# Moving the sample-attention steps and two vector-engine orders inside a two-layer hybrid decoder trunk

**Profile.** How to read it: one execution, slowest core, us unless ns; L and a number is a source line. 1 busy time by engine, 2 the same in 40 slices (tenths; PEclk the granted TensorE clock), 3 DMA queues, 4 the chain that set the end, 5 groups by cost and what they waited for, 6 DMA issues and landing times.

```text
span 2286.1 us, 35544 instructions
## 1 busy us (share of the span) xinstructions
PE 2183.1 (95%) x14132; PEld 1985.6 (87%) x14132; DVE 1653.5 (72%) x2018; ACT 980.4 (43%) x1773; POOL 825.8 (36%) x444
## 2 busy tenths in 40 slices
PE   7999999799999999999999999979999999999996
PEld 7997677799999998888799877769999999988885
DVE  1477767777788876787636687677778778767676
ACT  3226755444434434343322276454434443443332
POOL 1115255454455450320311242545455545311311
PEclk9999999899999999999999999999999999999998
DMA  5313166122332326666552122641232233375762
GB/s 158 86 36 78 40 189 192 47 67 77 88 86 60 86 73 217 224 217 208 168 140 48 50 49 93 177 147 52 81 86 73 72 88 86 96 253 184 240 217 92
DMA packets 208765, 269.74 MB, mean 118 GB/s; under 512 B 31952, under 2 KB 167376, under 8 KB 208528
## 3 DMA queue, kind: packets, MB, share of 16 engines
q1 hardware_dynamic: 208600, 267.46, 39.0%
HBM read 217.65 MB, written 46.13 MB: 115 GB/s over the span
## 4 chain that ended last, share of the span: by engine, by line
PE 79%; DVE 14%; ACT 4%; issue 2%; POOL 1%; DMA 0%; SPq 0%; ACTq 0%; DVEq 0%; POOLq 0%
PE ps L2080 40%; PE ps L1799 18%; PE ps L1764 9%; PE ps L2019 5%; DVE bnst L1260 1%; PE ps L1824 1%; DVE rl L1439 1%; PE ps L1903 1%; DVE rzc L1246 1%; PE ps L1929 1%; PE ps L1882 1%; DVE cb L1512 1%; PE ps L1918 1%; DVE Sb L1558 1%; PE ps L1828 1%
## 5 line engine op out<-in xcount | busy, mean ns | idle before, releaser
L2080 PE MATMUL ps<-bt,bh 128*128 128x272 f32 x3520 | 588.5, 290 | 19.4 <-issue 15.5
L2080 PEld LDWEIGHTS ps<-bt,bh 128*128 128x128 f32 x3520 | 502.2, 190 | 20.3 <-issue 20.3
L946 ACT ACTIVATE bh<-wblk 128x512 fp32r<-128x512 f32 x308 | 183.4, 623 | 487.9 <-POOL wblk L753 249.3
L2080 PE MATMUL ps<-bt,bl 128*128 128x272 f32 x1760 | 366.4, 290 | 0.0
L2080 PEld LDWEIGHTS ps<-bt,bl 128*128 128x128 f32 x1760 | 277.1, 190 | 0.0
L741 POOL TENSOR_TENSOR bl<-wblk,bh 128x512 fp32r<-128x512 f32 x98 | 164.6, 1683 | 297.5 <-ACT bh L946 297.5
L1799 PE MATMUL ps<-rh,ah 128*128 128x512 f32 x792 | 245.5, 391 | 5.8 <-DVE ah L1450 5.2
L1799 PE MATMUL ps<-rl,ah 128*128 128x512 f32 x792 | 244.1, 389 | 0.0
L2080 PE MATMUL ps<-ba,bh 128*128 128x272 f32 x1408 | 233.7, 288 | 1.7 <-POOL bl L741 1.7
L1439 DVE TENSOR_TENSOR rl<-wrow,rh 128x1024 fp32r<-128x1024 f32 x132 | 191.3, 1451 | 42.7 <-ACT rh L1002 42.2
L1363 DVE TENSOR_TENSOR bl<-wblk,bh 128x512 fp32r<-128x512 f32 x210 | 171.8, 851 | 62.2 <-ACT bh L946 62.2
(11 more groups left out here) (216 smaller groups left out, 4029.2 us busy)
## 6 DMA issues: line engine op xcount, KB each, us to landing
wrow<-in_w_down SPq DMA_DIRECT2D x132, 512.0 KB, 4.7
wblk<-in_w_up SPq DMA_DIRECT2D x88, 512.0 KB, 5.3
a_scr<-hg SPq DMA_DIRECT2D x44, 552.0 KB, 3.5
araw<-a_scr SPq DMA_DIRECT2D x88, 192.0 KB, 4.2
wrow<-in_w_out SPq DMA_DIRECT2D x48, 256.0 KB, 5.1
wrow<-in_w_out SPq DMA_DIRECT2D x24, 512.0 KB, 4.2
wraw<-in_w_in SPq DMA_DIRECT2D x10, 1024.0 KB, 6.0
z_scr<-rzc SPq DMA_DIRECT2D x16, 512.0 KB, 5.0
```

The costliest lines, as they stand in the source:

```text
L946: act.activation(bh[b][:], block_of(f, b), ACT.Copy).then_inc(S["u_hi"], 1)
L2080: e = nc.tensor.matmul(out[:, n, :], lhs, rhs[:, HW_ // 2 * n:HW_ // 2 * n + HW_ // 2], start=(k == 0 and m == 0), stop=(k == HK - 1 and m ...
```

**Old kernel.**

- median of 3 runs: 2288.24 us (2287.8 to 2288.93)
- profiled execution: 2287.8 us, span 2286.1 us
- TensorE matmul busy: 2183.1 us (95%)
- TensorE weight load busy: 1985.6 us (87%)
- VectorE busy: 1653.5 us (72%)
- ScalarE busy: 980.4 us (43%)
- GpSimd busy: 825.8 us (36%)
- chain that ended last: PE 79%, DVE 14%, ACT 4%, issue 2%

**Task.**

```python
h = x @ w_in                                   # columns: z_u, z_v, q, k, v
f = W_s @ LN(gelu(z_v)) + b                    # per 128-token chunk, W_s lower-triangular
attn = sink_attention(rotary(q), rotary(k), v) # window 128; the samples attend to a cache of 128 keys and to their own 8
mix = concat(gelu(z_u) * f, attn) @ w_out
x = LN(ALPHA * x + mix)
up = x @ w_up                                  # 1024 -> 2 * 2816
y = (gelu(conv3(up[gate])) * conv3(up[up])) @ w_down
x = LN(ALPHA * x + y)
```

**Change tried.** In ScalarE's queue `m_hi(l, 5)` moves from `kk == 6` to `kk == 7`, which is behind `hi_out` of unit 8. In VectorE's queue `m_lo(l, 4)` moves from ahead of the samples' score masking to behind the maximum chain. For `f == 0` of the up projection the joins u3, c22 and c21 move from ahead of `block_lo` of S2 and S1 to behind them, c21 last, as for every other `f`. In TensorE's queue the samples' scores move from behind `kk == 3` to behind `kk == 2`, the turned scores from behind `kk == 5` to behind `kk == 4`, and the values from behind tile 0 of the group to behind `kk == 5`.

```diff
@@ -1144,6 +1144,7 @@
                             act.wait_ge(S["s_pe"], 5 * l + 5)
                             act.activation(hT[:, T_Q:T_Q + 4, SEQ:T], ps[:, 6, 0:4 * NS].rearrange("p (j q) -> p j q", q=NS), ACT.Copy)\
                                 .then_inc(S["s_act"], 1)
+                        elif g == 0 and kk == 7:
                             m_hi(l, 5)
                         c = KD * g + kk
                         if c + 2 < OUTU:
@@ -1628,7 +1629,6 @@
                 dve.tensor_copy(kcT[:, :, 0:P], ps[:, 6:8, :].rearrange("p b (j s) -> p (b j) s", s=P)).then_inc(sd, 1)
                 m_lo(l, 2)
                 m_lo(l, 3)
-                m_lo(l, 4)
 
                 dve.wait_ge(S["s_pe"], 5 * l + 3)
                 src = ps[:, 6:8, :].rearrange("p b (g k) -> p (b g) k", k=256)
@@ -1644,6 +1644,7 @@
                                          op0=ALU.mult, op1=ALU.min).then_inc(sd, 1)
                 s_after(10)
                 dve.tensor_tensor(sst[:, 2, :], sst[:, 1, :], sinkp[:].to_broadcast([P, 4]), ALU.add).then_inc(sd, 1)
+                m_lo(l, 4)
                 dve.wait_ge(S["s_act"], 2 * l + 1)
                 dve.tensor_tensor(sst[:, 5, :], sst[:, 3, :], sst[:, 4, :], ALU.add).then_inc(sd, 1)
                 s_after(12)
@@ -1691,10 +1692,6 @@
                     joined(l, f, "v")
                     if f:
                         product(l, f - 1)
-                    else:
-
-                        for out in ("u3", "c22", "c21"):
-                            joined(l, f, out)
                     if not last:
                         block_lo(l, f + 1, B_S2)
                         block_lo(l, f + 1, B_S1)
@@ -1704,13 +1701,11 @@
                         rows_copy(l, f - 1)
                     if f >= RB and f % RB == 1:
                         rows_evac(l, f // RB - 1)
-                    if f:
-                        joined(l, f, "u3")
-                        joined(l, f, "c22")
+                    joined(l, f, "u3")
+                    joined(l, f, "c22")
                     if last:
                         act_lo(l, 1)
-                    if f:
-                        joined(l, f, "c21")
+                    joined(l, f, "c21")
                     if not last:
                         block_lo(l, f + 1, B_22)
                     else:
@@ -2001,7 +1996,7 @@
                                                  start=False, stop=(b == DB - 1))
                     e.then_inc(sp_, 1)
 
-                samp = {0: samp_turn, 1: samp_turn2, 3: samp_scores, 5: samp_turned}
+                samp = {0: samp_turn, 1: samp_turn2, 2: samp_scores, 4: samp_turned, 5: samp_values}
 
 
                 def out_hi(c):
@@ -2059,8 +2054,6 @@
                         if i < 2:
                             out_part(g, i, KD - 2, 0, out_lo(KD * g + KD - 2))
                         out_part(g, i, KD - 1, 0, out_lo(KD * g + KD - 1), stop=True).then_inc(S["c_done"], 1)
-                        if g == 0 and i == 0:
-                            samp_values()
 
 
                 b11 = [(ba[:, k, :], ba[:, 8 + k, :]) for k in range(HK)]
```

**After the run.** Run time went up by 1.1%.

The changed kernel takes 2314.25 us (2310.83 to 2319.25) against 2288.59 us for the kernel before: a ratio of 1.0108, 95% interval 1.0089 to 1.0128, so 1.1% slower. The profiled execution took 2311.23 us with a span of 2309.5 us, 23.4 us more than the span before.

A forecast was written before the change was run, and what follows sets the result against it. TensorE was taken to bound both stages, so only idle time between its matmuls counted. Output projection 5 + 5 us over two layers and up projection 2 + 1 us made 13 us more, 2301 us, range 2293 to 2307.

The forecast's parts named there:

- the turned scores: Output projection, each layer: the third subtraction delays sum and scaling, TensorE waits 2.7 us against 2.06; loss about 2.4 us.
- the late operand piece: Output projection, each layer: ScalarE's last piece behind unit 8's high part delays group 1's first transposes by 2.5 us.
- The early scores: Output projection, each layer: TensorE reaches the scores one unit earlier and stands about 1.7 us for the kcT copy.
- The late joins: Up projection: bank for the next feature block's first product free about 2 us late in layer 0; 1 us summed for layer 1.
- The rival for faster: Output projection: TensorE's 2.06 us wait vanishes in both layers, tile 1 follows tile 0 at once; 2284 us; chance of faster 0.1.

**Why the prediction was wrong.**

It had the direction and the places of the loss right, and the sizes wrong: it foretold 2301 us (2293 to 2307), 13 us more; the measured time was 2314.25 us, 25.7 us more. Of its three terms the two in the output projection were too small: 2.4 us a layer for the turned scores against 4.0 and a lower clock behind it, and 2.5 us a layer for the late operand piece against 5.0.

**The main cause.** Two lines, moved in queues that are worked off in strict order, make TensorE wait in the output projection of each layer. (1) VectorE's subtraction for the third operand piece, now behind the samples' maxima, holds back GpSimd's subtraction for the next weight rows, and that one then holds the two short VectorE operations that TensorE is waiting for. With this subtraction moved behind the whole sample chain, the time fell to 2305.26 us, and the stretch from the end of the attention to feature block 1 was 10.76 us shorter over both layers. (2) ScalarE's copy of the samples' operand piece, now behind a copy that must wait for TensorE, holds VectorE's queue, and with it the sum that frees the banks of the next group. With this one line put back the time was 2303.06 us and the stretch 10.05 us shorter; moved alone in the kernel before, it cost 11.2 us. Both together gave 2291.41 us, a ratio of 1.0000 (0.9991 to 1.0010) to the kernel before, and a stretch 21.15 us shorter, of the 23.66 us that the change had added to it.

**The early scores.** The prediction let TensorE wait 1.7 us for the copy of the cached keys. It waited 1.67 and 1.66 us. Right.

**The turned scores.** This is the failed step. The prediction charged a wait of 2.7 us ahead of the turned scores and a net loss of 2.4 us a layer. The wait was 4.25 and 4.31 us, and the step came 31.07 us into the stretch, hardly earlier than before (31.36), with a unit of 18 matmuls (4.25 us) still to be done: a loss of 4.25 - 0.29 = 4.0 us. What failed is the length and the role of the third subtraction. It was taken as 5.4 us (3/5 of a row of three) and as what the addition waits for directly. It ran 3.35 us, to 302.10 us, and so was hidden behind ScalarE's exponentials, which ended at 302.2 us. What cost time was what it set off: the 4-element addition took 2.13 us instead of 0.16, and the scaling 2.85 instead of 0.96, together 3.9 us. With the subtraction out of the way the same operations took 0.17 and 0.96 us, and the wait was 0.40 us. The row of before held a meeting itself: the third subtraction took 5.53 us there beside a GpSimd subtraction, and 3.34 and 3.35 us at its later places.

The Trainium skill, SBUF — State Buffer, section "SBUF: two separate sides", says that VectorE and GpSimd share a port pair, and that whoever has it keeps it for a whole instruction while the other is blocked; an operation of VectorE with two SBUF inputs needs it, against a GpSimd operation that reads SBUF. The traces agree: a GpSimd subtraction that alone takes 2.40 us spanned 5.05 us when VectorE's had started first, the addition ended 0.02 us and the scaling 0.8 us behind the end of a GpSimd subtraction, and the reciprocal with one input took 0.18 us throughout.

**The late operand piece.** The prediction foresaw this chain of waits, at 2.5 us a layer, which is half of what it cost. TensorE waited 2.94 us and then 0.91 or 0.58 us, none of which was there before, and the first transposes of group 1 came 10.35 us behind the group's first matmul; with the line put back it was 4.98. The term measures 5.0 us a layer, 10.05 us in both. The prediction left out two parts of it: VectorE's small subtraction met GpSimd there too (2.44 us against 0.64), and the clock was lower afterwards (0.62 of full from 328 to 337 us).

**The clock.** The prediction charged nothing for it. After the wait of 4.25 us the granted clock was 0.50 of full, the 1.2 GHz level, from 307 to 312 us, and the next twelve matmuls took 4.65 us; with the wait down to 0.40 us the clock stayed at 1.00, 2.4 GHz, and they took 3.04. A wait near 2 us may or may not have this price. In the kernel before, TensorE waited 2.06 us ahead of the turned scores in layer 0 and 2.05 us in layer 1, and the same eight matmuls behind them took:

```profile
307.19 3.53 PE L2019 MATMUL ps<-rh,mrow 128*128 128x512 f32 x8
...
1435.60 2.12 PE L2019 MATMUL ps<-rh,mrow 128*128 128x512 f32 x8
```

The granted clock was 0.61 from 306 to 310 us in the first case and 1.00 in the second.

**The late joins.** Foretold: 2 us in layer 0 and about 1 in layer 1. TensorE waited 1.92 and 2.2 us ahead of feature block 1; with the joins put back the stretch was 3.03 us shorter. Right in size. Whether later feature blocks make up for part of it, the times cannot tell at this size.

**The rival for faster** (the wait ahead of the turned scores vanishes because the chain starts a unit earlier and the third subtraction is shorter than assumed, 2284 us) has a true half. The subtraction was shorter, 3.35 us, and where neither meeting of VectorE and GpSimd happens that wait is 0.40 us against 2.06 before. But with both lines mended the kernel is as fast as before, not faster: it still has TensorE's wait for the scores, 2.44 and 1.62 us in the two layers, and the late joins. Whether the early steps would gain anything with the joins put back as well was not run.

**What to carry to other kernels.**

When a step is moved one unit earlier in TensorE's queue, list for each other engine what stands directly ahead of the operation that it now waits for, and what that waits for in turn; an operation behind a copy that needs TensorE's release inherits TensorE's progress. Where short two-input VectorE operations are on the path, look at what GpSimd starts in the same microseconds, and keep long VectorE subtractions away from that moment. Take the length of an operation from a row where the other engine was idle. Price a long wait of TensorE with the clock that follows it: here 1.6 us on twelve matmuls after a wait of 4.25 us.

**What the runs showed of the hardware beyond that.**

A VectorE addition of 128x4 elements took 2.13, 2.32 and 2.37 us beside a GpSimd subtraction of 128x1024, and 0.16 to 0.17 us without it; the GpSimd subtraction took 2.40 us alone and 5.05 us behind a VectorE subtraction of 128x3072. How many operations meet can differ from layer to layer of one execution: with TensorE's sample steps put back, only the addition met GpSimd in layer 0, and the addition and the scaling in layer 1, and the wait ahead of the turned scores was 0.77 us and 4.76 us. A wait of TensorE of 2.05 or 2.06 us was followed by a granted clock of 0.61 in one place and of 1.00 in another of the same execution.
